# Two of the six raw places of the feed-forward and the experts loaded from GpSimd's queue

### What is the reference?

```python
def swiglu(h, w_gate, w_up, w_down):
    return (jax.nn.silu(h @ w_gate) * (h @ w_up)) @ w_down
...
    for e in range(N_EXPERTS):
        a = jax.nn.silu(ht @ w_gate[e]) * (ht @ w_up[e])
        out = out + gates[:, e:e + 1] * (a @ w_down[e]).astype(jnp.float32)
...
        if layer % 2 == 0:
            x = x + swiglu(h, ffn_w_gate[j], ffn_w_up[j], ffn_w_down[j])
        else:
            x = x + moe_swiglu(h, moe_w_router[j], moe_b_router[j], moe_w_gate[j], moe_w_up[j], moe_w_down[j])
```

### What does the change do?

In phase B the blocks in raw places 2 and 3 are issued from GpSimd's queue, those in places 0, 1, 4 and 5 stay with SyncE. In the feed-forward these are the second two blocks of chunk 0 and all down blocks but the last two. In the experts they are, for each item, the two up blocks of chunk 0 and the down blocks of chunks 0 to 5: 14 of 42 blocks. GpSimd gets a `load` of its own, which waits on `split` as SyncE's does, counts up a semaphore `passed` on which nobody waits, and issues the DMA. GpSimd waits for `yt_turned` itself. Its root for the second norm stands behind its first two loads. For the later items it reads the number of items and the expert's index from `eid`, as SyncE does. Sizes, raw places, completion semaphores and all other engines stay as they are.

```diff
         @block.gpsimd
...
+            def load(layer, s, src, r=0, k=KH):
+
+                wait_split(pool, layer, "B", s, r)
+                pool.sem_inc(passed, 1)
+                dst = raw_slot(layer, "B", s)[:, 0:width(layer, "B", s)].rearrange("p (k n) -> p k n", k=k)
+                pool.dma_start(dst, src).then_inc(raw_b[s % RING_B], 16)
...
-                inverse_root(rstd2, ss2, D, rstd_ok)
+                pool.wait_ge(yt_turned, 4 * (layer + 1))
+                if layer == 0:
+                    for m in range(2):
+                        load(0, 2 + m, part(ffn[m], KH, KH, 0, C))
+                    inverse_root(rstd2, ss2, D, rstd_ok)
+                    for h in range(2):
+                        load(0, 8 + h, part(ffn_d, 0, 4, h * C, C))
+                    with pool.Fori(0, F_CHUNKS - 2) as i:
+                        for h in range(2):
+                            load(0, 14 + h, ffn_d[bass.ds(i * C + C, C), h * C:(h + 1) * C]
+                                 .rearrange("(k p) n -> p k n", p=P), r=i)
+                    load(0, F_SLOTS - 4, part(ffn_d, 4 * (F_CHUNKS - 1), 4, 0, C))
+                    load(0, F_SLOTS - 3, part(ffn_d, 4 * F_CHUNKS, HALF // P, 0, C), k=HALF // P)
+
+            def load_round(e, j):
+
+                def downs(i):
+
+                    for h in range(2):
+                        load(1, 8 + h, from_d(h, i * C + e * FE), r=i + j * E_CHUNKS, k=2)
+                for s in range(2, 4):
+                    load(1, s, from_gu(e, s, slice(0, C)), r=j * E_CHUNKS)
+                if isinstance(j, int):
+                    inverse_root(rstd2, ss2, D, rstd_ok)
+                with pool.Fori(0, E_CHUNKS - 1) as i:
+                    downs(i)
+
+            load_round(0, 0)
+            pool.wait_ge(route_ok, 1)
+            items = pool.value_load(eid[0:1, 15:16], min_val=NE, max_val=ITEMS)
+            with pool.Fori(1, items) as j:
+                load_round(pool.value_load(eid[0:1, bass.ds(j, 1)], min_val=0, max_val=NE - 1), j)
```

SyncE's list loses the same loads:

```diff
-                    for s, (m, h) in enumerate(((1, 0), (0, 0), (0, 1), (1, 1))):
+                    for s, (m, h) in enumerate(((1, 0), (0, 0))):
                         load(0, "B", s, part(gu[m], KH * h, KH, 0, C))
...
-                    for h in range(2):
-                        load(0, "B", 8 + h, part(wd, 0, 4, h * C, C))
...
-                            for h in range(2):
-                                load(1, "B", 8 + h, from_d(h, i * C + e * FE), r=i + j * E_CHUNKS, k=2)
```

More of the change, by code:

```diff
@@ L224, in build @@
         used = sem("used")
+        passed = sem("passed")
         ident_in, consts_in, x_in, out_done = sem("ident_in"), sem("consts_in"), sem("x_in"), sem("out_done")
@@ L375, in build, with part, run, from_gu @@
         block = ctx.enter_context(nc.Block())
+        ffn, ffn_d = (a["ffn_w_gate"][0], a["ffn_w_up"][0]), a["ffn_w_down"][0]
+        moe = [a[n][0].rearrange("e d f -> (e d) f") for n in ("moe_w_gate", "moe_w_up")]
+        moe_d = a["moe_w_down"][0].rearrange("e f d -> (e f) d")
+        def part(w, k0, kn, c0, n):
+            return w[k0 * P:(k0 + kn) * P, c0:c0 + n].rearrange("(k p) n -> p k n", p=P)
+        def run(w, k0, kn, c0, n):
+            return w[k0 * P:(k0 + kn) * P, bass.ds(c0, n)].rearrange("(k p) n -> p k n", p=P)
+        def from_gu(e, s, c0):
+            return moe[s // 2][bass.ds(e * D + KH * (s % 2) * P, KH * P), c0].rearrange("(k p) n -> p k n", p=P)
+        def from_d(h, f0):
+            return moe_d[bass.ds(f0 + h * (C // 2), C // 2), :].rearrange("(k p) n -> p k n", p=P)
         @block.sync
@@ L385, in load @@
                 sp.dma_start(dst, src).then_inc(sems[ordinal(layer, phase, s) % size], 16)
[L387 to L393, removed]
             xin = a["x"].rearrange("b (t p) d -> p (b t) d", p=P)
@@ L428, in _ @@
                 if layer == 0:
-                    gu, wd = (a["ffn_w_gate"][0], a["ffn_w_up"][0]), a["ffn_w_down"][0]
-                    for s, (m, h) in enumerate(((1, 0), (0, 0), (0, 1), (1, 1))):
+                    gu, wd = ffn, ffn_d
+                    for s, (m, h) in enumerate(((1, 0), (0, 0))):
                         load(0, "B", s, part(gu[m], KH * h, KH, 0, C))
@@ L438, in _ @@
                             load(0, "B", 10 + s, run(gu[s // 2], KH * (s % 2), KH, i * C + 2 * C, C), r=i)
-                        for h in range(2):
-                            load(0, "B", 14 + h, wd[bass.ds(i * C + C, C), h * C:(h + 1) * C]
-                                 .rearrange("(k p) n -> p k n", p=P), r=i)
                     s0 = F_SLOTS - 8
@@ L444, in _ @@
                         load(0, "B", s0 + s, part(gu[s // 2], KH * (s % 2), KH, F_CHUNKS * C, HALF))
-                    for h in range(2):
-                        load(0, "B", s0 + 4 + 2 * h, part(wd, 4 * (F_CHUNKS - 1), 4, h * C, C))
-                        load(0, "B", s0 + 5 + 2 * h, part(wd, 4 * F_CHUNKS, HALF // P, h * C, C), k=HALF // P)
-                else:
-                    gu = [a[n][0].rearrange("e d f -> (e d) f") for n in ("moe_w_gate", "moe_w_up")]
-                    wd = a["moe_w_down"][0].rearrange("e f d -> (e f) d")
+                    load(0, "B", s0 + 6, part(wd, 4 * (F_CHUNKS - 1), 4, C, C))
+                    load(0, "B", s0 + 7, part(wd, 4 * F_CHUNKS, HALF // P, C, C), k=HALF // P)
+                else:
                     def load_round(e, j):
[L454 to L462, removed]
+                        for s in range(2):
+                            load(1, "B", s, from_gu(e, s, slice(0, C)), r=j * E_CHUNKS)
                         with sp.Fori(0, E_CHUNKS - 1) as i:
                             for s in range(4):
-                                load(1, "B", 4 + s, from_gu(s, bass.ds(i * C + C, C)), r=i + j * E_CHUNKS)
-                            for h in range(2):
-                                load(1, "B", 8 + h, from_d(h, i * C + e * FE), r=i + j * E_CHUNKS, k=2)
+                                load(1, "B", 4 + s, from_gu(e, s, bass.ds(i * C + C, C)), r=i + j * E_CHUNKS)
                         for h in range(2):
```

### What does the profiler show before the change?

How to read it: one execution, slowest core, us unless ns; L and a number is a source line. 1 busy time by engine, 2 the same in 40 slices (tenths; PEclk the granted TensorE clock), 3 DMA queues, 4 the chain that set the end, 5 groups by cost and what they waited for, 6 DMA issues and landing times.

```text
span 1809.6 us, 23704 instructions
## 1 busy us (share of the span) xinstructions
PE 1791.9 (99%) x8778; PEld 1500.6 (83%) x8778; DVE 1408.1 (78%) x1223; ACT 1106.0 (61%) x989; POOL 43.6 (2%) x37
## 2 busy tenths in 40 slices
PE   9999999999999999999999999999999999999998
PEld 8788888888888888888888888888888888888886
DVE  6866577555678756779889889898898898898985
ACT  4445564434344466447767777777767676777774
POOL 1020000000000300000000000000000000000000
PEclk9999999999999999999999999999999999999999
DMA  6544347554345443459989989999999899899993
GB/s 239 209 162 140 117 164 277 187 186 139 117 163 198 153 139 120 159 210 344 396 307 381 385 303 397 342 324 399 331 356 393 300 387 379 302 398 327 345 397 136
DMA packets 215538, 484.40 MB, mean 268 GB/s; under 512 B 7488, under 2 KB 11840, under 8 KB 215360
## 3 DMA queue, kind: packets, MB, share of 16 engines
q1 hardware_dynamic: 215488, 483.70, 73.5%
HBM read 482.62 MB, written 1.05 MB: 267 GB/s over the span
## 4 chain that ended last, share of the span: by engine, by line
PE 93%; DVE 3%; ACT 2%; DMA 1%; issue 0%; SPq 0%; DVEq 0%; ACTq 0%
PE ps L555 28%; PE ps L557 28%; PE ps L556 28%; PE ps L560 6%; PE ps L564 4%; DVE sb_wlo L316 1%; ACT sb_whi L309 1%; DVE sb_w4b L1505 1%; DMA sb_ringa<-in_w_in_dram 1%; ACT sb_w L1174 0%; DVE sb_z L1524 0%; DMA sb_small<-in_small_dram 0%; DVE sb_w L1538 0%; ACT sb_ahi L1231 0%; ACT L1174 0%
## 5 line engine op out<-in xcount | busy, mean ns | idle before, releaser
L345 DVE TENSOR_TENSOR sb_wlo<-sb_z,sb_whi 128x2048 fp32r<-128x2048 f32 x334 | 755.5, 2289 | 99.4 <-ACT sb_whi L339 98.2
L339 ACT ACTIVATE sb_whi<-sb_z 128x2048 fp32r<-128x2048 f32 x333 | 632.9, 1922 | 198.5 <-PE ps L557 198.5
L555 PE MATMUL ps<-sb_whi,sb_hhi 128*128 128x512 f32 (+1 forms) x1752 | 689.5, 394 | 6.4 <-DVE sb_wlo L316 3.8
L556 PE MATMUL ps<-sb_whi,sb_hlo 128*128 128x512 f32 (+1 forms) x1752 | 678.3, 387 | 0.0
L557 PE MATMUL ps<-sb_wlo,sb_hhi 128*128 128x512 f32 (+1 forms) x1752 | 678.3, 387 | 0.0
L555 PEld LDWEIGHTS ps<-sb_whi,sb_hhi 128*128 128x128 f32 x1752 | 330.7, 189 | 77.3 <-issue 6.8
L557 PEld LDWEIGHTS ps<-sb_wlo,sb_hhi 128*128 128x128 f32 x1752 | 330.7, 189 | 68.5
L556 PEld LDWEIGHTS ps<-sb_whi,sb_hlo 128*128 128x128 f32 x1752 | 331.3, 189 | 63.1
L309 ACT ACTIVATE sb_whi<-sb_ringa 128x2048 fp32r<-128x2048 f32 (+1 forms) x90 | 168.6, 1879 | 154.3 <-DMA sb_ringa<-in_w_in_dram 97.3
L316 DVE TENSOR_TENSOR sb_wlo<-sb_ringa,sb_whi 128x2048 fp32r<-128x2048 f32 (+1 forms) x90 | 201.1, 2240 | 66.8 <-ACT sb_whi L309 66.4
L555 PE MATMUL ps<-sb_whi,sb_ahi 128*128 128x512 f32 x560 | 219.2, 391 | 0.0
(11 more groups left out here) (228 smaller groups left out, 1063.0 us busy)
## 6 DMA issues: line engine op xcount, KB each, us to landing
sb_z<-in_moe_w_gate_dram SPq DMA_DIRECT2D x112, 1024.0 KB, 7.1
sb_z<-in_moe_w_up_dram SPq DMA_DIRECT2D x112, 1024.0 KB, 7.5
sb_z<-in_moe_w_down_dram SPq DMA_DIRECT2D x112, 1024.0 KB, 7.1
sb_ringa<-in_w_in_dram SPq DMA_DIRECT2D x68, 1024.0 KB, 4.8
sb_z<-in_ffn_w_up_dram SPq DMA_DIRECT2D x10, 1024.0 KB, 5.9
sb_z<-in_ffn_w_gate_dram SPq DMA_DIRECT2D x10, 1024.0 KB, 5.1
sb_z<-in_ffn_w_down_dram SPq DMA_DIRECT2D x10, 1024.0 KB, 5.0
sb_ringa<-in_w_out_dram SPq DMA_DIRECT2D x8, 1024.0 KB, 5.0
```

The lines of the kernel that those rows point to most:

```text
L339: nc.scalar.activation(e_lane(s)[0], ringb[:, s % RING_B, :], ACT.Copy).then_inc(hi_done, 1)
L345: nc.vector.tensor_tensor(lo, ringb[:, s % RING_B, :], hi.bitcast(F32), ALU.subtract).then_inc(split, 1)
L555: nc.tensor.matmul(out, lh, rh, start=start, stop=False)
L556: nc.tensor.matmul(out, ll, rh, start=False, stop=False)
```

### What were the times without the change?

| | |
|---|---|
| median of 3 runs | 1812.36 us (1811.96 to 1813.3) |
| the profiled execution's own time | 1811.42 us |
| span of its instructions | 1809.6 us |
| busy: TensorE, VectorE, ScalarE, GpSimd | 1791.9, 1408.1, 1106.0, 43.6 us |
| moved by DMA | 484.40 MB, 268 GB/s on average |
| granted TensorE clock, mean | 0.994 |

### What was expected?

TensorE was taken to set the pace, with the experts' loads second, 10% behind. All parts cost 0 except the starts' 1.4 us: 1812.36 + 1.4 = 1813.8 us, range 1811.2 to 1828.

### Did it help?

About level: a run takes 0.29% more time than it did.

The changed kernel takes 1817.42 us (median of 13 runs, 1814.02 to 1821.23), the kernel before 1812.36 us beside it: a ratio of 1.0029, 95% interval 1.0019 to 1.0038. That is 5 us slower. The profiled execution of after took 1819.68 us with a span of 1818.0 us, 8.4 us longer than before's.

What follows compares the result with a forecast made beforehand.

Steps and rivals of the forecast that it cites:

- the zeros: Phase B: fewer SyncE issues, GpSimd's own work, feed-forward loads and expert loads were each to cost 0 us.
- the two starts: Phase B's start in each layer: GpSimd's blocks may overtake the last `w_out` block; 0 to 6.7 us, taken as 1.4.
- the likeliest case: Whole kernel: starts cost 0 to 6.7 us, all else hidden; 1812 to 1819 us, chance 76%.
- the 1.90 and 2.05 us in hand: Starts of layers 0 and 1: how late the last `w_out` block may be before TensorE's transposes wait.
- even sharing: Both starts: queues share bytes evenly, `w_out` is late by one block, 2.67 us; cost 0.77 + 0.62 = 1.4 us.
- the middle value: Both starts: the case taken between none and both blocks ahead; `w_out` 2.67 us late, 1.4 us in all.
- the upper bound: Both starts: both GpSimd blocks go ahead whole, `w_out` 5.34 us late; cost 3.44 + 3.29 = 6.7 us.
- adds nothing, narrowly: Starts: block 0 lands 5.3 us later, is split at 307.1 us, TensorE wants it about 307; cost 0.
- The DMA engines become the bound in the experts: Experts: interleaved queues lower the possible rate by over 9%, so loads pace items; 1820 to 1850 us, chance 12%.
- VectorE and GpSimd get in each other's way: Experts: VectorE held while GpSimd prepares loads; item up to 141 us, kernel to 1950 us; chance 8%.
- Faster: Whole kernel: earlier loads end TensorE waits, a gain over 0.2%, near 1808 us; chance 4%.
- the prediction's own line of 3.6 us: Whole kernel: about 0.2%, the smallest difference a measurement tells from no change.

Runs made afterwards that it cites:

- e1: Changed kernel with blocks 2 and 3 of both phase B starts back on SyncE, behind the last `w_out` block: 1811.75 us, ratio to before 1.0000.
- e2: Kernel before with only blocks 2 and 3 of the two phase B starts issued by GpSimd, all other loads on SyncE: 1819.19 us, 1.0041.
- e4: Kernel before, all loads on SyncE, with blocks 2 and 3 issued ahead of the last `w_out` block at both starts: 1820.22 us, 1.0051.
- e6: Kernel before with only block 3 of each phase B start issued by GpSimd: 1813.58 us, 1.0010.
- e3: Changed kernel with only layer 0's start undone, so GpSimd's early loads remain at layer 1's start: 1815.43 us, 1.0020.
- e5: Changed kernel with GpSimd's first two loads at both starts held until the last `w_out` block has landed: 1810.99 us, 1.0000.
- e9: Changed kernel with GpSimd's first issue at both starts held until the split that releases SyncE's last `w_out` issue: 1812.15 us, 0.9994.
- e10: Changed kernel with VectorE's add of the first half of x moved ahead of the last `w_out` block's split, both starts: 1813.62 us, 1.0010.
- e11: Kernel with only the starts' two blocks on GpSimd, each block in two loads of half the columns (1 KB rows): 1817.17 us, 1.0020.
- e7: Kernel before with GpSimd issuing only the last `w_out` block at both starts, SyncE going on at once with phase B's six blocks: 1820.58 us, 1.0047.

### Why was the prediction right or wrong?

**What bounds the kernel, and the zeros.** Right. SyncE's issues, the root, the feed-forward and the experts cost nothing (e1: 1.0000), the item is 123.83 us long, and the loss lies at the two starts, where the prediction put all of its sum. One window was misread on the way: the 130 GB/s "in the feed-forward" are those of 410 to 500 us, and its last loads go out before 462 us; from 290 to 410 us before moved 232 GB/s. The zero held all the same (e1). The time, 1817.42 us, is 3.6 us over the predicted 1813.8, inside its range and inside the likeliest case's 1812 to 1819.

**The starts: the step that was mis-sized.** "If the queues share evenly, the block is late by one block, 2.67 us, and they cost 0.77 + 0.62 = 1.4 us." The mechanism is the one that cost the time (e1, e2), and the 1.90 and 2.05 us in hand held: 5.3 us of lateness gave waits of 3.28 and 3.12 us in e4. But the block was 3.0 us late in layer 0 and 5.3 us in layer 1 in after, for waits of 1.02 + 3.16 = 4.2 us. Two things stood in place of even sharing. GpSimd's queue gets two thirds of the bytes while both are active; the prediction named that as its exception (longer packets) and did not price it. And the sharing does not begin at the issues but when the later queue's packets come through: in after, by the packets' start times, `w_out` moved alone for 2.5 us in layer 0 and for 1.2 us in layer 1, so one start was near the middle value and the other at the upper bound. The Trainium skill (DMA: Bandwidth & Descriptors, Queues, rings and completion order) has each engine take turns a packet at a time; the equal packet counts (136 and 135) agree.

The upper bound of 5.34 us was also too low as a bound, since blocks behind `w_out` on its own queue move bytes ahead of its last ones (e6). And some luck is in the time: e2, with the same two loads at the starts, waits 1.4 and 4.58 us and takes 1819.19 us, just past the end of the likeliest case. The middle of 1.4 us was one of several outcomes of a close race at the issue, not what either kernel showed.

**Block 0, "adds nothing, narrowly".** Right in after. In e3's profile it failed in layer 1: with `w_out` on time, block 0's lateness reached TensorE through VectorE's queue, a path that the sum followed for layer 0 alone.

**The clock.** Not in the sum. After layer 1's stand-still of 3 us the granted clock was 0.57 for 4 us, and the stretch from there to the first steady item lost 3.25 us more against before in the profiled executions. Over all runs the clock is an estimated 1.1 us of the loss at most. That the stand-still causes the fall is not shown: e4 stood still as long without one.

**The rivals.** "The DMA engines become the bound in the experts" is refuted by the item (123.83 us at 354 GB/s). "VectorE and GpSimd get in each other's way" is refuted by the subtracts, 2290 ns against 2289 before. "Faster" had nothing to come from: e5 and e9, which keep the second queue and lose nothing at the starts, stand at 1.0000 and 0.9994.

**The chances.** A result 0.28% above before lies beyond the prediction's own line of 3.6 us and so falls under "slower", which had 0.30; "same" had 0.66. The likeliest mechanism was right, and the 10 in 100 that it was given for more than 3.6 us look too few: 3.6 us was reached by layer 1's start alone (e3).

### What carries over to other kernels?

Moving loads to a second queue removes the order that one queue gives for free: look for the block that is wanted first at each place where both queues start together, and tie the second queue's first load to the same event, as e9 does with one wait. Price such a place by all of the other queue's bytes going first when the two issues lie within a microsecond of each other, and add something for the blocks behind on the same queue (1.4 us in e2's layer 1, 0.8 and 1.5 us in e6). Then look at what is queued behind the late step on an in-order engine: with one add moved e10 stands at 1.0010 in place of 1.0029.

### What did the runs show of the hardware that was not expected?

- GpSimd's loads of 2 KB rows go out in 4 KB packets, SyncE's in 2 KB packets, and while both queues are active they move equal numbers of packets (136 and 135 in 2 us), so that GpSimd's has two thirds of the bytes. With 1 KB rows its packets are 4 KB still (e11). The Trainium skill (DMA: Bandwidth & Descriptors, SWDGE vs HWDGE vs iDMA) gives 4096 B as the preferred upper size of the packets that GpSimd builds; the trace agrees.
- A queue whose packets come second gets its first one through late: GpSimd's stood 3.96 and 2.65 us behind its issue at after's two starts and 4.44 and 4.64 us in e7, against 1.47 us with SyncE's queue at rest. Why is open. A lead of GpSimd's issue of 0.45 us went with a block 5.3 us late, one of 0.08 us with a block on time (after and e3, layer 1).
- How late a block came was, in all six cases counted (after, e2, e6), the extra bytes that moved on both queues before it landed, divided by 410 GB/s, to within 0.1 us. Part of them (0.67 MB in e6, layer 1) were issued behind it on its own queue.
- After TensorE had stood still for 3 us, its granted clock fell to 0.57 for 4 us in after; after 3.12 us in e4's layer 1 it stayed at 1.00.
